# Row loads issued behind silu, x copied by two engines, and half of the first projection placed between modulation units

## The edit

The 22 row loads, which ScalarE issued behind the squares of x, are issued right behind silu. The matmuls of the first warm-up go from 5 to 8, and the 4 behind the transposes of x are gone. VectorE copies two of the four quarters of x out of PSUM. The step `modulate 0` moves ahead of unit 5, and a new step `ev_first` behind it runs the first projection job for the first four of its eight row blocks (k = 0 to 3); the other four run where the whole job ran.

```diff
     ada(0, 0, 1, 0)
+    step("modulate", 0)
+    step("ev_first")
     ada(0, 0, 1, 1)
-    step("modulate", 0)
     ada(0, 1, 1, 0)
     ada(0, 1, 1, 1)
     step("second_split")
...
             def load_x():
                 act.wait_ge(S("c_turned"), 1)
                 nc.scalar.activation(silu_c[:, :], PJ[0][:, 0:KD], ACT.Silu).then_inc(S("silu_c"), 1)
-                for q in range(4):
+                load_all_rows()
+                for q in (0, 2):
                     act.wait_ge(S("x_turned"), q + 1)
                     nc.scalar.activation(x[:, 2 * q:2 * q + 2, :], M[q][:, :].rearrange("p (c t) -> p c t", c=2), ACT.Copy).then_inc(S("x_ready"), 1)
...
             def first_sum():
                 act.preload_act_table_set(LOG_EXP)
-                squares(0, x, E_["sq"], lambda e, q: e.wait_ge(S("x_ready"), q + 1), load_all_rows)
+                act.wait_ge(S("x_ready"), 4)
+                for q in range(4):
+                    nc.scalar.activation(ar(E_["sq"] + 2 * q, 2), x[:, 2 * q:2 * q + 2, :], ACT.Square).then_inc(S("squares"), 1)
+                plain_root(0)
...
+            def load_x():
+                for q in (1, 3):
+                    dve.wait_ge(S("x_turned"), q + 1)
+                    V.tensor_copy(x[:, 2 * q:2 * q + 2, :], M[q][:, :].rearrange("p (c t) -> p c t", c=2)).then_inc(S("x_ready"), 1)
...
-                for _ in range(5):
+                for _ in range(8):
                     nc.tensor.matmul(M[1][:, 0:T], K("ones"), cst[:, 0:T], start=True, stop=True)
...
-                for _ in range(4):
-                    nc.tensor.matmul(PJ[1][:, 0:T], K("ones"), cst[:, 0:T], start=True, stop=True)
...
+            def ev_first():
+                run_job(("ev", 0), range(KD // 2))
...
-            def run_job(key):
+            def run_job(key, rows_in=None):
                 j = jobs[key]
+                if key == ("ev", 0) and rows_in is None:
+                    rows_in = range(KD // 2, KD)
...
                     (u, k, xc), un, width = steps_[s], units[steps_[s][0]], blocks[fb]
+                    if rows_in is not None and s not in rows_in:
+                        continue
```

More of the change, by code:

```diff
@@ L931, in split_to @@
                     nc.scalar.activation(w_of(units[u])[0][:, 0:n], raw_of(u)[:, 0:n], ACT.Copy).then_inc(S("split_hi"), 1)
-            def squares(n, src, sq, wait, behind=None):
-                for q in range(4):
[L935 to L940, removed]
             def plain_root(n):
@@ L1929, in _ @@
                          at_s=at_s, mixed=mixed, ffn_pre=ffn_pre, ffn_fold=ffn_fold, ffn_eps=sq_eps, turn_p=turn_p, split_p=split_p, ple_x=ple_x,
-                         ple_post=ple_post, ada_half=ada_half, modulate=modulate, first_sum=first_sum, first_split=first_split, ada_gate=ada_gate, ada_rest=ada_rest, ada_last=ada_last, first_scale=first_scale, norm_part=norm_part, norm=norm, final_part=final_part, final_norm=final_norm, sgu_w=sgu_w, sgu_v=sgu_v, windows=windows, sgu_z=sgu_z, gla_z=gla_z, gla_decay=gla_decay, gla_att=gla_att, gla_n=gla_n, sb_z=sb_z, sb_c=sb_c)
+                         ple_post=ple_post, load_x=load_x, ada_half=ada_half, modulate=modulate, first_sum=first_sum, first_split=first_split, ada_gate=ada_gate, ada_rest=ada_rest, ada_last=ada_last, first_scale=first_scale, norm_part=norm_part, norm=norm, final_part=final_part, final_norm=final_norm, sgu_w=sgu_w, sgu_v=sgu_v, windows=windows, sgu_z=sgu_z, gla_z=gla_z, gla_decay=gla_decay, gla_att=gla_att, gla_n=gla_n, sb_z=sb_z, sb_c=sb_c)
             def evac(key):
@@ L2551, in run_pair @@
                             m.then_inc(S("projected"), 1)
-            def run_job(key):
+            def ev_first():
+                run_job(("ev", 0), range(KD // 2))
+            steps["ev_first"] = ev_first
+            def run_job(key, rows_in=None):
                 j = jobs[key]
+                if key == ("ev", 0) and rows_in is None:
+                    rows_in = range(KD // 2, KD)
                 if not j["steps"]:
```

## The program it belongs to

```python
def rmsnorm(x, g):
    y = x * rsqrt(mean(x * x, -1) + EPS)
    return y * g

def ada_modulate(x, c, norm_g, ada_w, ada_b):
    ada = silu(c) @ ada_w + ada_b                  # 1024 -> 3 * 1024
    shift, scale, gate = split(ada, 3, -1)
    return rmsnorm(x, norm_g) * (1.0 + scale) + shift, gate

def even_layer(x, c, ...):
    h, gate_res = ada_modulate(x, c, norm_g, ada_w, ada_b)
    a, u, v, gate = split(h @ in_w, EVEN_SIZES)    # the first projections
    ...
```

## Baseline

| what | value |
|---|---|
| median of 3 runs | 955.1 us (953.59 to 955.68) |
| the profiled execution | 957.95 us, span 956.2 us |
| PE busy, whole span | 934.0 us (98%) |
| PE busy, 0 to 3 us and 8 to 13 us | 0.08 us and 3.65 us |
| PE busy, 24 to 28 us and 28 to 34 us | 2.62 us and 5.30 us |
| PE busy, 38 to 44 us and 44 to 48 us | 6.00 us and 3.65 us |
| PE busy, 48 to 100 us | 52.00 us |
| DVE busy, 48 to 60 us | 11.19 us |
| DMA, 8 to 80 us | 328 to 393 GB/s |
| PE waits before 110 us | first constants 2.9, x 1.6, row loads 1.5, VectorE accumulator 0.6, `w_lo` 0.3 us |

### Its profile

How to read it: one execution, slowest core, us unless ns; L and a number is a source line. 1 busy time by engine, 2 the same in 40 slices (tenths; PEclk the granted TensorE clock), 3 DMA queues, 4 the chain that set the end, 5 groups by cost and what they waited for, 6 DMA issues and landing times.

```text
span 956.2 us, 19525 instructions
## 1 busy us (share of the span) xinstructions
PE 934.0 (98%) x8649; PEld 903.9 (95%) x8649; DVE 640.4 (67%) x737; ACT 522.2 (55%) x613; POOL 2.1 (0%) x14
## 2 busy tenths in 40 slices
PE   8899999999999999999999999999999999999998
PEld 7899999999999999999899998999889999999998
DVE  2897887865586455667689876465666665466565
ACT  3545444445555568954585663377556654454445
POOL 0000000000000000000000000000000000000000
PEclk9999999999999999999999999999999999999998
DMA  9999557874568444467354444143326466555521
GB/s 339 355 361 340 176 168 233 288 240 141 168 220 262 136 133 133 130 211 234 98 172 134 136 131 134 51 128 132 110 66 212 134 208 223 185 177 192 176 97 45
DMA packets 153439, 172.30 MB, mean 180 GB/s; under 512 B 4000, under 2 KB 137692, under 8 KB 153228
## 3 DMA queue, kind: packets, MB, share of 16 engines
q1 hardware_dynamic: 151696, 167.43, 54.1%
q10 hardware_dynamic: 1660, 3.63, 1.1%
HBM read 170.00 MB, written 1.05 MB: 179 GB/s over the span
## 4 chain that ended last, share of the span: by engine, by line
PE 50%; DVE 5%; ACT 3%; issue 1%; DVEq 0%
PE pj L2588 39%; PE pj L2547 1%; PE pj L2549 1%; PE pj L2548 1%; ACT w_hi L931 1%; PE pj L2403 1%; PE m_all L2042 1%; PE m_all L2310 1%; PE m_all L2293 1%; PE m_all L2437 1%; PE m_all L2464 0%; DVE w_lo L1432 0%; DVE work L1859 0%; PE m_all L2296 0%; DVE small L1860 0%
## 5 line engine op out<-in xcount | busy, mean ns | idle before, releaser
L1432 DVE TENSOR_TENSOR w_lo<-raw,w_hi 128x2048 fp32r<-128x2048 f32 (+1 forms) x126 | 285.3, 2269 | 133.0 <-ACT w_hi L931 132.3
L2588 PE MATMUL pj<-h_hi,w_hi 128*128 128x256 f32 x1224 | 348.1, 284 | 3.4 <-DVE h_lo L1868 1.1
L2588 PE MATMUL pj<-h_lo,w_hi 128*128 128x256 f32 x1224 | 342.0, 279 | 0.0
L2588 PE MATMUL pj<-h_hi,w_lo 128*128 128x256 f32 x1224 | 341.7, 279 | 0.0
L931 ACT ACTIVATE w_hi<-raw 128x2048 fp32r<-128x2048 f32 (+1 forms) x126 | 237.8, 1890 | 52.7 <-PE pj L2588 34.5
L2588 PEld LDWEIGHTS pj<-h_hi,w_hi 128*128 128x128 f32 x1224 | 229.2, 187 | 8.4 <-issue 6.1
L2588 PEld LDWEIGHTS pj<-h_lo,w_hi 128*128 128x128 f32 x1224 | 229.4, 187 | 0.4
L2588 PEld LDWEIGHTS pj<-h_hi,w_lo 128*128 128x128 f32 x1224 | 229.2, 187 | 0.2
L2588 PE MATMUL pj<-y_hi,w_hi 128*128 128x256 f32 x592 | 166.1, 281 | 1.0 <-issue 0.8
L2588 PE MATMUL pj<-y_lo,w_hi 128*128 128x256 f32 x592 | 165.3, 279 | 0.0
L2588 PE MATMUL pj<-y_hi,w_lo 128*128 128x256 f32 x592 | 165.1, 279 | 0.0
(11 more groups left out here) (404 smaller groups left out, 1106.8 us busy)
## 6 DMA issues: line engine op xcount, KB each, us to landing
raw<-in_odd_in_w_dram SPq DMA_DIRECT2D x28, 1024.0 KB, 5.5
raw<-in_w_in_dram SPq DMA_DIRECT2D x23, 1024.0 KB, 5.4
raw<-in_ada_w_dram SPq DMA_DIRECT2D x22, 1024.0 KB, 7.1
raw<-in_w_ff_in_dram SPq DMA_DIRECT2D x16, 1024.0 KB, 5.3
raw<-in_w_ff_out_dram SPq DMA_DIRECT2D x16, 1024.0 KB, 5.3
raw<-in_even_in_w_dram SPq DMA_DIRECT2D x13, 1024.0 KB, 5.1
raw<-in_even_out_w_dram SPq DMA_DIRECT2D x8, 1024.0 KB, 5.7
raw<-in_odd_out_w_dram SPq DMA_DIRECT2D x8, 1024.0 KB, 5.7
```

Source lines behind the costliest of these rows:

```text
L1432: V.tensor_tensor(lo[:, 0:n], raw_of(u)[:, 0:n], hi[:, 0:n].bitcast(F32), ALU.subtract).then_inc(done, 1)
L2588: m = nc.tensor.matmul(to, a_, b_, start=(s == 0 and q == 0 and (fb == 0 or not together)), stop=(s == len(steps_) - 1 and q == 2), skip_g ...
```

## Measured

Run time stayed within half a per cent, up by 0.20%.

The changed kernel takes 956.03 us (median; 954.38 to 957.89 us in 16 of 17 runs, and one run of 1837.21 us that is left out) against 954.14 us for the kernel before on the same chip (17 runs, 953.11 to 955.68 us). The ratio is 1.0020, with a 95% interval of 1.0012 to 1.0028: the change costs 1.9 us (1.1 to 2.7).

A forecast was written before the change was run, and what follows sets the result against it. It took the serial chain to the second projection job's `w_lo` as the bound: 3.95 us cost against 3 gained, about 0.9 us later, giving 956.0 us, with 954.0 to 958.3 us in 8 of 10 cases.

The forecast's parts named there:

- What sets the end: Second projection job's start: it waits for its `w_lo`, ending a serial chain at 44.30 us; the change is worth that shift.
- What is freed: ScalarE's root, no longer behind row-load issues, comes at about 21 us; scaling and `mod` move up 3 us, at most 3.65.
- What is added: VectorE finishes four lower `h_lo` before unit 5, which ends 6.7 us behind `mod`, not 2.75: costs 3.95 us.
- The half job: On TensorE it fills a gap before unit 5, leaves an equal one before the upper blocks, and does not set the end.
- The way to a faster end: ScalarE's chain runs tighter, scaling gains its full 3.65 us, upper blocks follow faster: about 953 us; faster by over 0.2%: 0.08.
- The way to a slower end: TensorE, idle after the transposes, runs unit 0's 3.73 us at half pace, eating the gain: about 959 us; slower: 0.24.

## Looking back

### Why the prediction was right

**The main cause.** The measured loss of 1.9 us (1.1 to 2.7) comes in the main from the order in which VectorE does its work. In the new order it has to finish the four lower subtractions (`h_lo`) ahead of unit 5's sums, and for these it waits on ScalarE. `mod` is the scale that the lower modulation needs, and the second `w_lo` is the low part of the weights that the second projection job needs. From the end of `mod` to the end of the second `w_lo` it is 14.41 and 14.44 us in two profiles of the kernel before, and 18.29, 18.30, 18.30 and 18.29 us in four profiles with the new order. With the early row loads, the longer warm-up and the shared copying of x, but the steps in their old order, the kernel took 0.4 us less than before (interval -1.3 to +0.5); with the new order alone it took 3.5 us more (2.4 to 4.6); with the whole change except that the first job stayed undivided, 1.1 us more (0.1 to 2.1).

The order does not cost its 3.88 us (18.29 less 14.41) in full. When `mod` comes early, the old order too takes 17.32 us, because VectorE then waits 1.83 and 1.26 us for loads of `ada_w`. Beside that profile the changed kernel's second `w_lo` ends 1.97 us later: 0.97 us is the order, and 1.00 us is a later `mod`, in the main because unit 0 ran in part at the 1.2 GHz level (5.47 us against 3.84). How often it does so was not measured.

- *What sets the end.* The prediction said that the change is worth what it moves the start of the second projection job, and that this waits at the end of a serial chain: unit 5 on VectorE, units 5 to 7 on TensorE, the upper modulation, the subtraction. Right: from the end of unit 5 on VectorE to the second `w_lo` it is 11.65 to 11.66 us in six of the eight profiles. The other two are the kernel with the old order and the early row loads, where the load of unit 7 comes in between (12.64), and the changed kernel with unit 5 moved ahead of the subtractions on VectorE alone, where the half job stands in TensorE's way (16.42). The start of the second job itself moved a bit more, by 1.03 us, since TensorE ran a part of the first job's second half at the 1.2 GHz level. That TensorE has no gap from 48 us on holds to 100 us; behind that there are gaps (busy for 490.5 of the 497 us from 97 to 594 us), but the distance of the two traces stays between 0.9 and 1.2 us.
- *What is freed.* The root was to come at about 21 us, and `mod` 3 us sooner. Measured: 20.69 us, and 3.21 us beside the profile of the kernel before. But that execution was a long one (957.95 us). With the old loads, warm-up and copies and the new order alone, another execution had the root at 20.75 us and `mod` at 26.74, where the changed kernel has 20.69 and 26.68. And the early loads, warm-up and copies alone gained 0.4 us in the times, not 3. This term was sized from one execution and is too large for the others.
- *What is added.* The four subtractions ahead of unit 5 were to cost 3.95 us. Measured: 3.88 us beside the kernel before. This step was worked out from rows of the kernel before alone: ScalarE's chain of 3.4 us, one subtraction and unit 5's own 2.85 us, added up instead of overlapped. In the changed kernel they are 3.40, 0.48 and 2.84 us.
- *The sum, and what was luck.* The forecast added 0.9 us to 955.1 us, the median of three runs of the kernel before; seventeen runs put that median at 954.14 us, and the loss at 1.9 us, with 0.9 outside its interval (1.1 to 2.7). So the direction and the mechanism were right, but that 956.0 us was met to 0.03 us is luck: the base was 1 us too high and the loss 1 us too small. Beside the profile of the kernel before the trace has 0.67 us at the second `w_lo`, 1.03 us at the start of the second job and up to 1.16 us by 594 us, less than the times; both profiled executions of the kernel before (957.95 and 956.48 us) took longer than its median, which would explain it. Beside the kernel with the old order and the early row loads, whose profile has a mean granted clock of 1.000, it is 2.35 us at the start of the second job and 2.1 us at 550 us, and the times differ by 2.3 us. Why the kernel before starts quickly or slowly is not settled.
- *The half job.* The prediction said that the half job taken out fills a gap before unit 5 and leaves one of equal size before the upper blocks, and that TensorE's work there did not set the end. The first half is not so: TensorE waited 0.62 us before unit 5 in the kernel before, and 1.41 us in the changed kernel although it ran the half job there. The rest is: with 24 matmuls fewer to run behind unit 7, it stood idle for 1.93 us before the upper blocks, and with matmuls of ones in that gap the second `w_lo` ended at 45.01 us instead of 44.97.
- *The way to a faster end was too hopeful.* It was told as a scaling that gains its full 3.65 us, for about 953 us. In the kernel with the new order and an undivided job `mod` came 3.95 us sooner than before, more than that, and the second `w_lo` moved from 44.30 only to 44.23 us. And with the old order a gain of 4.21 us at `mod` was worth 1.30 at `w_lo`. The arrival of the loads was a limit that the prediction did not look for.
- *The way to a slower end came in part.* Unit 0 was to run at half pace behind TensorE's idle time. In the changed kernel's profile it did so for a while: granted 0.50 from 14 to 17 us, 5.47 us instead of 3.73. In the kernel with the undivided job, where it took 3.84 us, `mod` came 0.74 us sooner. So it ate a part of the gain, not all of it. The idle time came from the change itself: ScalarE issued row loads until 11.38 us and copied x only then, though TensorE had it transposed at 10.72, and the four matmuls that stood behind the transposes are gone.

The Trainium skill's page "TensorE: Matmul & The Clock Gate" says in its opening table that the queues of ScalarE and VectorE are strict FIFO. The trace agrees: in the changed kernel VectorE stood idle for 1.53, 0.38 and 0.37 us in front of subtractions that waited for ScalarE, with unit 5 next in line, and began unit 5 only at 30.48 us, when the last subtraction was ending (30.56).

### What to carry to other kernels

Where every engine walks one schedule in order, a step that is moved forward to feed one engine is moved forward on all of them. Before moving it, add up on each engine what now stands in front of the work that others wait for, waits included: here 3.88 us on VectorE, to give TensorE a half job early that it then lacked in a later gap of 1.93 us. A gain ahead of a stream of loads is worth only what the arrival of the next load leaves of it: 1.30 us of 4.21 here. And a term taken from one profiled execution is only as typical as that execution: the start of this kernel moved by 3 us between executions, more than the change was worth.

### What the runs showed of the hardware

TensorE's clock fell after rather short idle times, and not each time. It fell to half behind 1.85 us of idle time in the changed kernel (unit 0: granted 1.00 up to 13 us, 0.50 from 14 us) and behind 2.18 us in the kernel where VectorE did unit 5 ahead of the subtractions (0.50 from 32 to 34 us). Behind 1.93 us in front of the upper blocks it fell in the changed kernel (0.50 from 41 us), but in the kernel with the new order alone the same idle 1.93 us at the same place was followed by a granted clock of 1.00 (40 to 44 us). Behind 1.04 and 0.79 us in front of unit 0, with the old order and with the undivided job, it did not fall.

The Trainium skill's page "TensorE: Matmul & The Clock Gate", part 1, says that the lower level is the default, that activity releases it, and that how many matmuls run at the lower level varies from run to run of one kernel. This case agrees: behind the same warm-up the same transposes took 3.67, 3.27 and 1.97 us in three executions of the old start, and `mod` ended at 29.89, 30.16 and 26.74 us. The clock is not all of that: the transposes, which waited for x, also began at different times (9.35, 10.11 and 8.67 us). And the granted clock of a row does not always tell the pace: the transposes of 3.67 us ran at 7 matmuls per us (10 to 12 us) with a granted clock of 1.00, the same pace as those of 3.27 us with 0.50 (11 to 13 us).
